# Modulation units beside the first FFN: three units of 256 columns per pair of tiles, products ahead of sums on GpSimd, and norms on three tile buffers

## The chip, the cores and the metric

The kernel runs on one core of a Trainium2 chip. The metric is the device time of one execution in microseconds (us).

## The reference

One layer of a diffusion backbone on 128 context tokens and 1024 latent tokens, model width 1024, everything in float32: a SwiGLU FFN at half weight, a token mixer (RWKV-7 scan in both directions plus a Fourier mix), a second SwiGLU FFN, and a final norm. Each sub-layer is normed and modulated by nine rows of 1024 values that come from a conditioning vector:

```
mod = (silu(c) @ ada_w + ada_b).reshape(9, 1024)         # once for context, once for latents
h = rmsnorm(x, norm_w[0]) * (1 + mod[1]) + mod[0]
x = x + 0.5 * mod[2] * swiglu(h, ffn1_w13, ffn1_w2)      # swiglu: (silu(a) * b) @ w2, a and b from h @ w13
h = rmsnorm(x, norm_w[1]) * (1 + mod[4]) + mod[3]
x = x + mod[5] * token_mixer(h)
h = rmsnorm(x, norm_w[2]) * (1 + mod[7]) + mod[6]
x = x + 0.5 * mod[8] * swiglu(h, ffn2_w13, ffn2_w2)
```

`ada_w` has 1024 x 9216 values, 37.7 MB. The hidden width of an FFN is 2816, 22 tiles of 128.

## The kernel before, in words

All activations lie transposed, features on partitions: x is 8 feature tiles (KT) by 1152 tokens, and the tokens are worked in NC = 3 chunks of 384 (CH). A float32 product is made of three reduced-precision products, so each operand is split into a high and a low part (`h_hi`, `h_lo`, `whi`, `wlo`, `g_hi`, `g_lo`).

**The FFN (`hidden_stage`)** goes over 11 pairs of hidden tiles. A pair has six steps (par, c), two tiles by three chunks: TensorE makes the up projection of a tile and chunk (48 matmuls, L759), ScalarE the activation (L821), VectorE the product `g` (L824), and the low parts. After the steps named in `DOWN`, (1, 1), (1, 2) and the next pair's (0, 0), TensorE makes the down projection of a chunk (L774), and VectorE adds it to x (L660). SP loads the weights, 512 KB per tile and kind.

**The opening (class `Opening`)** belongs to the first FFN. Sections 0 to 2 of the modulation (a section is one row of 1024 values, for both conditions) are made by TensorE from `ada_first` and `ada_third`: `rows_of` multiplies, ScalarE copies the rows, `turn` brings them onto partitions, and VectorE adds the bias (`add_section`, L458) and makes the scales. The sections 3 to 8 are made beside the FFN by GpSimd, in `sections`. They are cut into 24 units of 256 columns (QW). A unit has eight steps k, one per 128 rows of `ada_w`: a load of 128 x 256 values into one of two tiles (`ada_beside`, L418), a product with the conditioning column for both conditions (L432, 128 x 512), and for k > 0 a sum into the unit's accumulator (L441). The loads are issued by GpSimd itself, on its own queue. This is the loop:

```
product(n) -> acc or product tile; wait for its end; load(n + 2) into the tile just read; acc += product tile
```

There are four accumulators (`section_sum`), so unit u waits until unit u - 4 has been turned. When a unit is done GpSimd signals `unit_ready` (L444). In the pairs 3 to 8, TensorE turns four units per pair (`sum_up`, L329: the accumulators times a column of ones): two after its up projection (0, 2) and two after (1, 0), each after a wait for `unit_ready`; VectorE adds the bias after step (1, 0), and TensorE waits for that after (1, 1). After pair 8 VectorE makes the remaining scales and gates (`finish`). All queues are in order, and the order is written out by hand.

**The norm (class `Norm`; `Opening` has a version of its own).** Per chunk, squares are summed by TensorE with a matrix of ones (L140), ScalarE takes the root (L151), VectorE the reciprocal (L200). Then, tile by tile (24 tiles m, eight per chunk): VectorE makes `x_normed` (L205, in the opening L515), ScalarE `h_hi` (L162, L380) and GpSimd `h_full` (L178, L402) from it, and VectorE `h_lo`, their difference (L190, L495). `x_normed` and `h_full` have two tiles each, VectorE makes low tile m - 1 behind normed tile m, and the last low tile of a chunk comes before the next chunk's reciprocal. `Norm` is used for the mixer (n = 1, its projection is L1283) and the second FFN (n = 2).

Of the kernel before, what the change touches and what calls it, by code (L numbers as in the profile page):

```python
# [29 lines left out]
NORM_EPS = 1e-6  # L30
GN_EPS = 64e-5
# [62 lines left out]
class Norm:  # L94
# [3 lines left out]
    def __init__(self, kit, ctx, n, h_hi, h_lo):  # L98
# [3 lines left out]
        self.rms = buf("rms", [P, CH])  # L102
        self.inv = buf("inv_rms", [P, 2, CH])
        self.xn = buf("x_normed", [P, 2, CH])
        self.full = buf("h_full", [P, 2, CH])
        self.scratch_width = 13 * CH
# [37 lines left out]
    def scalar(self, act, split_weights):  # L144
        nc, kit = self.kit.nc, self.kit

        def root(c):
            act.wait_ge(self.stat_done, KT * (c + 1))
            if c:
                act.wait_ge(self.inv_ready, c)  # L150
            nc.scalar.activation(self.rms[:], kit.banks[4 + c][:, 0:CH], ACT.Sqrt, scale=1.0 / D,  # L151
                                 bias=kit.eps[:, 0:1]).then_inc(self.rms_ready, 1)
# [3 lines left out]
        for m in range(NC * KT):  # L156
# [4 lines left out]
            for cond, a, b in segments(c):  # L161
                ins = nc.scalar.activation(self.at(self.h_hi, k, c)[:, a:b], self.xn[:, m % 2, a:b], ACT.Identity,  # L162
                                           bias=kit.mod[:, 3 * self.n, k, cond:cond + 1],
                                           scale=kit.scale[:, self.n, k, cond:cond + 1])
# [4 lines left out]
    def pool(self, pool):  # L169
        nc, kit = self.kit.nc, self.kit  # L170
        self.squares(2, pool, 1)
        for m in range(NC * KT):
            c, k = divmod(m, KT)
            pool.wait_ge(self.xn_ready, m + 1)
            if m >= 2:
                pool.wait_ge(self.h_ready, m - 1)
            for cond, a, b in segments(c):
                ins = nc.gpsimd.tensor_scalar(self.full[:, m % 2, a:b], self.xn[:, m % 2, a:b],  # L178
# [4 lines left out]
    def vector(self, dve, split_weights):  # L183
        nc, kit = self.kit.nc, self.kit

        def low(m):
# [3 lines left out]
            nc.vector.tensor_tensor(self.at(self.h_lo, k, c), self.full[:, m % 2],  # L190
# [3 lines left out]
        for m in range(NC * KT):  # L194
            c, k = divmod(m, KT)
            if k == 0:
                if c:
                    low(m - 1)
                dve.wait_ge(self.rms_ready, c + 1)
                nc.vector.reciprocal(self.inv[:, c % 2], self.rms[:]).then_inc(self.inv_ready, 1)  # L200
                dve.wait_ge(self.inv_ready, c + 1)
            if m >= 2:
                dve.wait_ge(self.hi_ready, m - 1)
                dve.wait_ge(self.full_ready, m - 1)
            nc.vector.tensor_tensor(self.xn[:, m % 2], self.at(kit.x, k, c), self.inv[:, c % 2],  # L205
                                    ALU.mult).then_inc(self.xn_ready, 1)
            if k:
                low(m - 1)
        low(NC * KT - 1)
# [3 lines left out]
class Opening(Norm):  # L213
# [7 lines left out]
    SUMS = {(0, 2): (0, 1), (1, 0): (2, 3)}  # L221
    AT = 384
    TURN_BANK = (7, 4, 7)

    def __init__(self, kit, ctx, scratch, tag):
# [3 lines left out]
        with ExitStack() as before:  # L229
            self.first = before.enter_context(nc.sbuf_tensor("ada_first", [P, 2, 4, 2, D], F32))  # L230
        h_hi = ctx.enter_context(nc.sbuf_tensor(f"h_hi_{tag}", [P, KT, T], F32R))
# [7 lines left out]
        self.xn = buf("x_normed", [P, 2, CH])  # L239
        self.full = buf("h_full", [P, 2, CH])  # L240
        self.rows = self.sq[:].rearrange("p o b t -> p (o b t)")[:, 0:4 * 512].rearrange("p (s h x) -> p s h x", s=2, h=2)
# [17 lines left out]
    def beside(self, buf):  # L259
        self.acc, self.product = buf("section_sum", [P, 4, 2, self.QW]), buf("section_product", [P, 2, self.QW])  # L260
# [36 lines left out]
    def turn(self, pe, i):  # L297
        pe.wait_ge(self.S["mod_rows_ready"], i * 2 + 2)
        for mt in range(KT):
            mm = self.nc.tensor.matmul(self.kit.banks[self.TURN_BANK[i]][:, 2 * mt:2 * mt + 2],  # L300
                                       self.rows[:, i % 2, mt // 4, (mt % 4) * P:(mt % 4 + 1) * P], self.select[:],
# [3 lines left out]
    def tensor(self, pe):  # L305
# [15 lines left out]
    def sum_up(self, pe, i, quarters, x_added):  # L321

        pe.wait_ge(x_added, i * 24)
        for q in quarters:
            pe.wait_ge(self.S["unit_ready"], i * 4 + (q - 11))
            for mt in range(2):
                for cond in range(2):
                    at = self.AT + 2 * (2 * q + mt) + cond
                    mm = self.nc.tensor.matmul(self.kit.banks[7][:, at:at + 1], self.acc[:, q, cond, mt * P:(mt + 1) * P],  # L329
                                               self.kit.ones[:, 0:1], start=True, stop=True)  # L330
            mm.then_inc(self.S["unit_turned"], 1)
# [3 lines left out]
    def copy_rows(self, act, i, banks):  # L335
        for half in range(2):
            act.wait_ge(self.S["mod_rows_done"], 2 * i + half + 1)
            if i == 2:
                act.wait_ge(self.S["mod_turned"], 1)
            self.nc.scalar.activation(self.rows[:, i % 2, half], self.kit.banks[banks[half]][:], ACT.Copy)\  # L340
# [12 lines left out]
    def scalar(self, act, split_weights):  # L353
# [22 lines left out]
        for m in range(NC * KT):  # L376
            c, k = divmod(m, KT)
            act.wait_ge(self.xn_ready, m + 1)
            for cond, a, b in segments(c):
                ins = nc.scalar.activation(self.at(self.h_hi, k, c)[:, a:b], self.xn[:, m % 2, a:b], ACT.Identity,  # L380
# [7 lines left out]
    def pool(self, pool):  # L388
# [7 lines left out]
        for m in range(NC * KT):  # L396
            c, k = divmod(m, KT)
            pool.wait_ge(self.xn_ready, m + 1)
            if m >= 2:
                pool.wait_ge(self.h_ready, m - 1)  # L400
            for cond, a, b in segments(c):
                ins = nc.gpsimd.tensor_scalar(self.full[:, m % 2, a:b], self.xn[:, m % 2, a:b],  # L402
                                              kit.scale[:, 0, k, cond:cond + 1], kit.mod[:, 0, k, cond:cond + 1],
                                              ALU.mult, ALU.add)
            ins.then_inc(self.full_ready, 1)

    def sections(self, pool):
# [5 lines left out]
        units = [(i, q) for i in range(3, 9) for q in range(4)]  # L413

        def load(n):
            u, k = divmod(n, KT)
            i, q = units[u]
            pool.dma_start(self.raw[:, n % 2], self.kit.dram["ada_w"][i, k // 2, :, k % 2, q * QW:(q + 1) * QW])\  # L418
                .then_inc(self.unit_loaded[n % 2], 16)
        load(0)  # L420
        load(1)
        step = 0
        for u in range(len(units)):
            if u >= 4:
                pool.wait_ge(S["unit_turned"], u - 3)
            acc = self.acc[:, u % 4]
            for k in range(KT):
                n = KT * u + k
                pool.wait_ge(self.unit_loaded[n % 2], 16 * (n // 2 + 1))
                if step:  # L430
                    pool.wait_ge(S["unit_step"], step)
                nc.gpsimd.tensor_tensor(self.product[:] if k else acc,  # L432
                                        self.raw[:, n % 2:n % 2 + 1].broadcast_to([P, 2, QW]),
                                        self.silu[:, k].rearrange("p (c t) -> p c t", t=1).broadcast_to([P, 2, QW]),
                                        ALU.mult).then_inc(S["unit_step"], 1)
                step += 1
                pool.wait_ge(S["unit_step"], step)
                if n + 2 < KT * len(units):
                    load(n + 2)
                if k:  # L440
                    ins = nc.gpsimd.tensor_tensor(acc, acc, self.product[:], ALU.add).then_inc(S["unit_step"], 1)  # L441
                    step += 1
            pool.wait_ge(S["unit_step"], step)
            pool.sem_inc(S["unit_ready"], 1)  # L444
# [3 lines left out]
    def add_section(self, dve, i):  # L448
        nc, kit, S = self.nc, self.kit, self.S
        a = PACK["ada_b"][0]  # L450
        bias = kit.vec[:, a:a + 9 * KT].rearrange("p (i m c) -> p i m c", i=9, c=1)
        if isinstance(i, int):
            dve.wait_ge(S["mod_turned"], i + 1)
            out, bias, bank, at = kit.mod[:, i:i + 1], bias[:, i:i + 1], self.TURN_BANK[i], 0
        else:
            dve.wait_ge(S["unit_turned"], i * 4 - 8)
            out, bias, bank, at = kit.mod[:, bass.ds(i, 1)], bias[:, bass.ds(i, 1)], 7, self.AT
# [1808 lines left out]
```

## Time and profile before

| what | value |
|---|---|
| median of 3 runs | 3318.6 us (3316.32 to 3326.79) |
| the profiled execution, its own time | 3318.82 us |
| its span in the trace | 3317.0 us |
| mean granted TensorE clock | 0.95 of full |
| TensorE busy | 2978.8 us, 90% |
| VectorE, GpSimd, ScalarE busy | 1503.2, 877.9 and 770.0 us |
| HBM traffic | 79 GB/s over the span |

A row of the trace names a line of the kernel, the engine (PE is TensorE, PEld its weight loads, DVE VectorE, ACT ScalarE, POOL GpSimd, SP SyncE), what is written and read, a count and times. Idle time stands with what ended it: "<-POOLq L444" is a semaphore that GpSimd's queue raised on line 444. The granted clock is a share of TensorE's full clock.

### The profile page before, as it was taken

How to read it: one execution, taken by the hardware profiler on the slowest of the kernel's cores; microseconds unless marked ns; L12 is line 12 of the kernel's file. 1: busy time of each engine (PE TensorE's matmuls, PEld its weight loads, DVE VectorE, ACT ScalarE, POOL GpSimd, SP SyncE). 2: the span in 40 equal slices, each digit the busy share in tenths (PEclk: the TensorE clock that was granted, in tenths of full speed). 3: DMA queues.
4: the chain of work that ended last, by engine and by line, in shares of the span. 5: the costliest groups of instructions: out<-in, count | busy, mean ns of one | idle time of the engine just before them, and what ended most of it. 6: DMA issues, size and time to landing. Idle time of an engine off the chain costs nothing. (4 is left out here: it accounts for less than half of the span.)

```text
span 3317.0 us, 56526 instructions
## 1 busy us (share of the span) xinstructions
PE 2978.8 (90%) x23320; PEld 2816.9 (85%) x23320; DVE 1503.2 (45%) x2475; ACT 770.0 (23%) x1286; POOL 877.9 (26%) x870
## 2 busy tenths in 40 slices
PE   7999987679798799999599996979979999999998
PEld 4999987679797798999488873769969999999996
DVE  4543432333334436342487847334563343334334
ACT  4111101111012323443033333321141111111112
POOL 4821888888201201222112113012240000000000
PEclk8999988889899899999699998989999999999999
DMA  6211222221112143344544312242111111111111
GB/s 242 79 52 60 80 59 78 70 77 55 39 38 90 47 139 117 140 150 159 161 99 97 88 48 78 82 157 75 48 35 56 50 44 39 38 38 38 38 38 63
DMA packets 187989, 263.88 MB, mean 80 GB/s; under 512 B 80816, under 2 KB 136112, under 8 KB 186288
## 3 DMA queue, kind: packets, MB, share of 16 engines
q1 hardware_dynamic: 178608, 236.35, 22.0%
q0 software_dynamic: 9216, 25.18, 2.7%
q8 instruction: 122, 2.00, 0.3%
q14 instruction: 43, 0.35, 0.0%
HBM read 206.35 MB, written 55.12 MB: 79 GB/s over the span
## 5 line engine op out<-in xcount | busy, mean ns | idle before, releaser
L660 DVE SCALAR_TENSOR_TENSOR x<-bank,gate,x 128x128 f32<-128x128 f32 (+1 forms) x832 | 411.3, 515 | 210.0 <-PE bank L774 209.5
L824 DVE TENSOR_TENSOR g_ffn<-act_out_ffn,bank 128x384 f32<-128x384 f32 x132 | 73.1, 554 | 759.8 <-ACT act_out_ffn L821 759.8
L821 ACT ACTIVATE act_out_ffn<-bank 128x384 f32<-128x384 f32 x132 | 64.9, 492 | 1403.7 <-PE bank L759 1403.7
L759 PE MATMUL bank<-h_hi_ffn,wlo_a_ffn 128*128 128x384 f32 x1056 | 365.2, 346 | 19.7 <-DVE g_ffn L824 8.2
L759 PE MATMUL bank<-h_lo_ffn,whi_a_ffn 128*128 128x384 f32 x1056 | 362.5, 343 | 0.0
L759 PE MATMUL bank<-h_hi_ffn,whi_a_ffn 128*128 128x384 f32 x1056 | 362.4, 343 | 0.0
L759 PE MATMUL bank<-h_hi_ffn,whi_b_ffn 128*128 128x384 f32 x1056 | 355.3, 336 | 0.0
L759 PE MATMUL bank<-h_hi_ffn,wlo_b_ffn 128*128 128x384 f32 x1056 | 355.3, 336 | 0.0
L759 PE MATMUL bank<-h_lo_ffn,whi_b_ffn 128*128 128x384 f32 x1056 | 355.3, 336 | 0.0
L774 PE MATMUL bank<-g_hi_ffn,wlo_d_ffn 128*128 128x384 f32 x1056 | 353.0, 334 | 2.4 <-DVE g_lo_ffn L682 2.4
L774 PE MATMUL bank<-g_lo_ffn,whi_d_ffn 128*128 128x384 f32 x1056 | 352.8, 334 | 0.0
L774 PE MATMUL bank<-g_hi_ffn,whi_d_ffn 128*128 128x384 f32 x1056 | 352.8, 334 | 0.0
L1283 PE MATMUL bank<-h_hi_mix,wlo_in 128*128 128x384 f32 x840 | 290.6, 346 | 24.2 <-DVE h_lo_mix L190 18.0
L1283 PE MATMUL bank<-h_hi_mix,whi_in 128*128 128x384 f32 x840 | 283.6, 338 | 0.0
L1283 PE MATMUL bank<-h_lo_mix,whi_in 128*128 128x384 f32 x840 | 283.5, 338 | 0.0
L759 PEld LDWEIGHTS bank<-h_hi_ffn,wlo_a_ffn 128*128 128x128 f32 x1056 | 204.9, 194 | 22.1 <-issue 8.8
L441 POOL TENSOR_TENSOR section_sum_ffn<-section_sum_ffn,section_product_ffn 128x512 f32<-128x512 f32 x168 | 221.0, 1315 | 3.7
L759 PEld LDWEIGHTS bank<-h_lo_ffn,whi_a_ffn 128*128 128x128 f32 x1056 | 204.5, 194 | 0.0
L759 PEld LDWEIGHTS bank<-h_hi_ffn,whi_a_ffn 128*128 128x128 f32 x1056 | 203.9, 193 | 0.0
L774 PEld LDWEIGHTS bank<-g_hi_ffn,wlo_d_ffn 128*128 128x128 f32 x1056 | 198.2, 188 | 3.0 <-DVE g_lo_ffn L682 3.0
L759 PEld LDWEIGHTS bank<-h_hi_ffn,wlo_b_ffn 128*128 128x128 f32 x1056 | 198.3, 188 | 0.0
L759 PEld LDWEIGHTS bank<-h_hi_ffn,whi_b_ffn 128*128 128x128 f32 x1056 | 198.3, 188 | 0.0
(252 smaller groups left out, 5475.9 us busy)
## 6 DMA issues: line engine op xcount, KB each, us to landing
ada_beside_ffn<-in_ada_w POOLq DMA_DIRECT2D x192, 128.0 KB, 2.6
raw_a_ffn<-in_ffn_w SPq DMA_DIRECT2D x44, 512.0 KB, 4.7
raw_b_ffn<-in_ffn_w SPq DMA_DIRECT2D x44, 512.0 KB, 5.3
raw_d_ffn<-in_ffn_w SPq DMA_DIRECT2D x44, 512.0 KB, 3.6
raw_in<-in_w_in SPq DMA_DIRECT2D x35, 512.0 KB, 5.2
mix<-row_out SPq DMA_DIRECT2D x23, 576.0 KB, 3.1
sc_ar<-streams SPq DMA_DIRECT2D x36, 256.0 KB, 3.5
sc_bkv<-streams SPq DMA_DIRECT2D x36, 256.0 KB, 4.2
```

Of the source, the lines that this page charges most:

```text
L441: ins = nc.gpsimd.tensor_tensor(acc, acc, self.product[:], ALU.add).then_inc(S["unit_step"], 1)
L660: ins = nc.vector.scalar_tensor_tensor(xs, kit.banks[4 + d % 4][:, a:b], kit.gate[:, gate, d, cond:cond + 1], xs, ALU.mult, ALU.add)
L759: mm = nc.tensor.matmul(kit.banks[2 * slot + j][:, 0:CH], w[q][:, par, cols], v[:, k, toks], start=(k == 0 and m == 0), stop=(k == ku - 1 ...
L774: mm = nc.tensor.matmul(kit.banks[4 + d % 4][:, 0:CH], w["d"][:, par, cols], v[par][:, c], start=(par == 0 and m == 0), stop=(par == 1 and ...
L821: return self.nc.scalar.activation(out, a, ACT.Silu)
L824: self.nc.vector.tensor_tensor(g32, act_out, b, ALU.mult).then_inc(g32_ready, 1)
L1283: mm = nc.tensor.matmul(bank[3 * par + c][:, 0:CH], wt[:, par, cols], v[:, k, toks], start=(k == 0 and m == 0), stop=(k == KT - 1 and m == 2))
```

## The change

Beside the first FFN, three units per pair of tiles are turned instead of four, one each after the up projections (0, 1), (0, 2) and (1, 0), in the pairs 2 to 9 instead of 3 to 8. There are three accumulators instead of four and two product tiles instead of one. GpSimd's loop is written anew: in step n it makes product n, then sum n - 1, then waits for product n - 1 and issues load n + 1. VectorE adds six columns of the modulation per pair (`add_units`) in place of a section. In the opening, the rows of the first two sections have a buffer of their own, TensorE turns section 0 before it multiplies section 1, and VectorE makes the first three normed tiles and the weight splits ahead of the scales. All norms have three tiles of `x_normed` and `h_full` (the opening's third lies in the squares' buffer), and low tile m - 2, not m - 1, comes behind normed tile m; in `Norm` the chunk's last low tiles are no longer ahead of the next reciprocal, and the root writes into `inv_rms` itself. The core of the diff:

```diff
+DEEP, LAG = 3, 2
@@ Norm.scalar
-            if c:
-                act.wait_ge(self.inv_ready, c)
-            nc.scalar.activation(self.rms[:], kit.banks[4 + c][:, 0:CH], ACT.Sqrt, scale=1.0 / D,
+            if c >= 2:
+                act.wait_ge(self.xn_ready, KT * (c - 1))
+            nc.scalar.activation(self.inv[:, c % 2], kit.banks[4 + c][:, 0:CH], ACT.Sqrt, scale=1.0 / D,
@@ Norm.pool (the same in Opening.pool)
-            if m >= 2:
-                pool.wait_ge(self.h_ready, m - 1)
+            if m >= DEEP:
+                pool.wait_ge(self.h_ready, m - DEEP + 1)
@@ Norm.vector
             if k == 0:
-                if c:
-                    low(m - 1)
                 dve.wait_ge(self.rms_ready, c + 1)
...
-            if k:
-                low(m - 1)
-        low(NC * KT - 1)
+            if m >= LAG:
+                low(m - LAG)
+        for m in range(NC * KT - LAG, NC * KT):
+            low(m)
@@ Opening
-    SUMS = {(0, 2): (0, 1), (1, 0): (2, 3)}
+    SUMS = {(0, 1): 0, (0, 2): 1, (1, 0): 2}
+    PAIRS = (2, 10)
@@ Opening.tensor
         self.rows_of(pe, 0, (0, 1))
-        self.rows_of(pe, 1, (2, 3))
         pe.wait_ge(self.S["select_loaded"], 16)
         pe.wait_ge(self.rms_ready, 3)
         self.turn(pe, 0)
+        self.rows_of(pe, 1, (2, 3))
         self.turn(pe, 1)
@@ Opening.sum_up
-        for q in quarters:
-            pe.wait_ge(self.S["unit_ready"], i * 4 + (q - 11))
+        pe.wait_ge(self.S["unit_ready"], i * 3 + (j - 5))
@@ Opening.sections, the new loop
+        def product(n):
+            u, k = divmod(n, KT)
+            pool.wait_ge(self.unit_loaded[n % 2], 16 * (n // 2 + 1))
+            if k == 0 and u >= 3:
+                pool.wait_ge(S["unit_turned"], u - 2)
+            if n >= 2 and (n - 2) in summed:
+                pool.wait_ge(S["unit_step"], summed[n - 2])
+            nc.gpsimd.tensor_tensor(self.product[:, n % 2] if k else self.acc[:, u % 3],
...
+        def add(n):
+            u, k = divmod(n, KT)
+            if k:
+                pool.wait_ge(S["unit_step"], max(made[n], summed.get(n - 1, made[n - 1])))
+                nc.gpsimd.tensor_tensor(self.acc[:, u % 3], self.acc[:, u % 3], self.product[:, n % 2], ALU.add)\
+                    .then_inc(S["unit_step"], 1)
...
+            if k == KT - 1:
+                pool.wait_ge(S["unit_step"], step)
+                pool.sem_inc(S["unit_ready"], 1)
+        self.load_rows(pool, 0)
+        self.load_rows(pool, 1)
+        for n in range(total + 1):
+            if n < total:
+                product(n)
+            if n:
+                add(n - 1)
+            if 1 <= n < total - 1:
+                pool.wait_ge(S["unit_step"], made[n - 1])
+                self.load_rows(pool, n + 1)
@@ Opening.vector
+        for m in range(DEEP):
+            normed(m)
         self.add_section(dve, 0)
+        split_weights()
         self.add_section(dve, 1)
         dve.wait_ge(S["section_added"], 2)
         self.scales(0, S["scale_ready"])
-        split_weights()
...
+            low(m)
+            if m + DEEP < NC * KT:
+                normed(m + DEEP)
@@ hidden_stage, TensorE
-                with pe.Fori(1, 3) as i:
-                    pair(i)
-                with pe.Fori(3, 9) as i:
+                pair(1)
+                with pe.Fori(*opening.PAIRS) as i:
                     pair(i, beside=True)
-                with pe.Fori(9, pairs) as i:
-                    pair(i)
+                pair(pairs - 1)
```

## Rows read from the trace of the kernel before

**Rows 1.** The page: busy time, and the largest list of DMA issues.

```profile
PE 2978.8 (90%) x23320; PEld 2816.9 (85%) x23320; DVE 1503.2 (45%) x2475; ACT 770.0 (23%) x1286; POOL 877.9 (26%) x870
...
ada_beside_ffn<-in_ada_w POOLq DMA_DIRECT2D x192, 128.0 KB, 2.6
```

**Rows 2.** Windows over single pairs, first FFN: each engine's busy time (count).

```profile
core 0: us, PE busy (x) PEld busy (x) DVE busy (x) ACT busy (x) POOL busy (x), PEclk, DMA share, GB/s
261.30:340.40 79.10, 79.10 (x466) 79.10 (x465) 32.02 (x51) 11.79 (x18) 16.00 (x17) 1.00 0.16 49
340.40:440.10 99.70, 82.97 (x466) 82.88 (x466) 37.91 (x51) 11.83 (x19) 85.80 (x88) 0.90 0.25 74
867.50:943.40 75.90, 75.90 (x434) 75.90 (x434) 29.62 (x56) 11.81 (x19) 0.00 (x0) 1.00 0.12 41
```

**Rows 3.** TensorE's waits: us in total, times, longest.

```profile
PE bank L329 <- POOLq L444: 114.9, 5, 25.8
```

**Rows 4.** Timeline of ScalarE, first FFN: start, us, what, idle before.

```profile
235.85 0.49 ACT L821 ACTIVATE act_out_ffn<-bank 128x384 f32<-128x384 f32 x1 [13.97 <-PE bank L759]
...
320.19 0.49 ACT L821 ACTIVATE act_out_ffn<-bank 128x384 f32<-128x384 f32 x1 [5.81 <-PE bank L759]
...
340.42 0.49 ACT L821 ACTIVATE act_out_ffn<-bank 128x384 f32<-128x384 f32 x1 [6.58 <-PE bank L759]
...
867.53 0.49 ACT L821 ACTIVATE act_out_ffn<-bank 128x384 f32<-128x384 f32 x1 [33.62 <-PE bank L759]
```

**Rows 5.** Timeline of GpSimd in the section loop.

```profile
321.02 1.04 POOL L432 TENSOR_TENSOR section_sum_ffn<-ada_beside_ffn,cond_silu 128x512 f32<-128x512 f32 x1 [127.57 <-PE bank L329]
...
354.82 0.58 POOL L418 DMA_DIRECT2D ada_beside_ffn<-in_ada_w  x1 [0.30 <-POOL section_product_ffn L432]
355.42 1.30 POOL L441 TENSOR_TENSOR section_sum_ffn<-section_sum_ffn,section_product_ffn 128x512 f32<-128x512 f32 x1
356.86 1.04 POOL L432 TENSOR_TENSOR section_product_ffn<-ada_beside_ffn,cond_silu 128x512 f32<-128x512 f32 x1
```

**Rows 6.** Timeline of GpSimd: the loop's first loads and product.

```profile
83.52 1.27 POOL L418 DMA_DIRECT2D ada_beside_ffn<-in_ada_w  x2 [0.97 <-DVE h_lo_ffn L495]
86.26 1.59 POOL L432 TENSOR_TENSOR section_sum_ffn<-ada_beside_ffn,cond_silu 128x512 f32<-128x512 f32 x1 [1.48 <-DMA ada_beside_ffn<-in_ada_w]
```

**Rows 7.** Line L418 in two windows of one load each.

```profile
DMA to landing us min/median/max: 2.6/2.6/2.6
...
DMA to landing us min/median/max: 6.2/6.2/6.2
```

**Rows 8.** GpSimd's groups: count | busy us, mean ns | idle before.

```profile
L441 POOL TENSOR_TENSOR section_sum_ffn<-section_sum_ffn,section_product_ffn 128x512 f32<-128x512 f32 x168 | 221.0, 1315 | 3.7
L432 POOL TENSOR_TENSOR section_product_ffn<-ada_beside_ffn,cond_silu 128x512 f32<-128x512 f32 x168 | 188.2, 1120 | 27.9 <-DMA ada_beside_ffn<-in_ada_w 7.2
...
L432 POOL TENSOR_TENSOR section_sum_ffn<-ada_beside_ffn,cond_silu 128x512 f32<-128x512 f32 x24 | 25.5, 1064 | 134.8 <-PE bank L329 127.6 <-POOL section_sum_ffn L441 5.8 <-DMA ada_beside_ffn<-in_ada_w 1.5
```

**Rows 9.** Timeline: TensorE's last unit; the first FFN's end on VectorE.

```profile
854.88 1.87 PE L329 MATMUL bank<-ones,section_sum_ffn 128*128 128x1 f32 x8 [23.74 <-POOLq L444]
...
1054.16 0.62 DVE L660 SCALAR_TENSOR_TENSOR x<-bank,gate,x 128x384 f32<-128x384 f32 x1 [0.43 <-PE bank L774]
```

**Rows 10.** Norms: two waits; two tiles on GpSimd; a reciprocal.

```profile
PE bank L1283 <- DVE h_lo_mix L190: 18.0, 2, 9.8
...
PE bank L759 <- DVE g_ffn L824: 8.2, 2, 5.3
...
77.39 2.33 POOL L402 TENSOR_SCALAR h_full_n<-x_normed_n,scale,mod 128x384 f32<-128x384 f32 x2 [0.50 <-DVE x_normed_n L515]
...
1082.15 2.54 DVE L200 RECIPROCAL inv_rms_n<-rms_n 128x384 f32<-128x384 f32 x1
```

**Rows 11.** Timeline, opening: second weight split, first h_hi tiles.

```profile
44.92 1.22 DVE L652 TENSOR_TENSOR wlo_b_ffn<-raw_b_ffn,whi_b_ffn 128x1024 fp32r<-128x1024 f32 x1
...
46.70 1.86 ACT L380 ACTIVATE h_hi_ffn<-x_normed_n,mod,scale 128x128 fp32r<-128x128 f32 x4 [4.91 <-DVE x_normed_n L515]
```

More of the change, by code:

```diff
@@ L101, in __init__ @@
         self.sq = buf("square", [P, 3, 2, CH])
-        self.rms = buf("rms", [P, CH])
         self.inv = buf("inv_rms", [P, 2, CH])
-        self.xn = buf("x_normed", [P, 2, CH])
-        self.full = buf("h_full", [P, 2, CH])
-        self.scratch_width = 13 * CH
+        xn, full = buf("x_normed", [P, DEEP, CH]), buf("h_full", [P, DEEP, CH])
+        self.xn, self.full = ([v[:, i] for i in range(DEEP)] for v in (xn, full))
+        self.scratch_width = (8 + 2 * DEEP) * CH
         self.sq_ready = [kit.sem(f"sq_ready_{o}_n{n}") for o in ("act", "dve", "pool")]
@@ L230, in __init__ @@
             self.first = before.enter_context(nc.sbuf_tensor("ada_first", [P, 2, 4, 2, D], F32))
+            rows = before.enter_context(nc.sbuf_tensor("mod_rows", [P, 2, 2, D // 2], F32))
         h_hi = ctx.enter_context(nc.sbuf_tensor(f"h_hi_{tag}", [P, KT, T], F32R))
@@ L319, in third_turn, with sum_up @@
         self.turn(pe, 2)
-    def sum_up(self, pe, i, quarters, x_added):
+    def sum_up(self, pe, i, j, x_added):
         pe.wait_ge(x_added, i * 24)
-        for q in quarters:
-            pe.wait_ge(self.S["unit_ready"], i * 4 + (q - 11))
[L326 to L331, printed above, removed]
+        pe.wait_ge(self.S["unit_ready"], i * 3 + (j - 5))
+        for mt in range(2):
+            for cond in range(2):
+                at = self.AT + 4 * j + 2 * mt + cond
+                mm = self.nc.tensor.matmul(self.kit.banks[7][:, at:at + 1], self.acc[:, j, cond, mt * P:(mt + 1) * P],
+                                           self.kit.ones[:, 0:1], start=True, stop=True)
+        mm.then_inc(self.S["unit_turned"], 1)
     def copy_rows(self, act, i, banks):
@@ L337, in copy_rows @@
             act.wait_ge(self.S["mod_rows_done"], 2 * i + half + 1)
-            if i == 2:
-                act.wait_ge(self.S["mod_turned"], 1)
-            self.nc.scalar.activation(self.rows[:, i % 2, half], self.kit.banks[banks[half]][:], ACT.Copy)\
+            self.nc.scalar.activation(self.rows[i][:, half], self.kit.banks[banks[half]][:], ACT.Copy)\
                 .then_inc(self.S["mod_rows_ready"], 1)
@@ L412, in sections @@
         pool.wait_ge(S["silu_ready"], 4)
-        units = [(i, q) for i in range(3, 9) for q in range(4)]
-        def load(n):
+        total = self.UNITS * KT
+        step, made, summed = 0, {}, {}
+        def product(n):
+            nonlocal step
             u, k = divmod(n, KT)
[L417 to L435, printed above, removed]
+            pool.wait_ge(self.unit_loaded[n % 2], 16 * (n // 2 + 1))
@@ L436, in sections @@
+            step += 1
+            made[n] = step
+        def add(n):
+            nonlocal step
+            u, k = divmod(n, KT)
[3 more added lines that the diff above has]
+                    .then_inc(S["unit_step"], 1)
                 step += 1
+                summed[n] = step
+            if k == KT - 1:
                 pool.wait_ge(S["unit_step"], step)
-                if n + 2 < KT * len(units):
-                    load(n + 2)
@@ L786, in pair @@
                         if opening and (early or beside) and (par, c) == (1, 1):
[L787 removed]
+                            pe.wait_ge(opening.S["section_added"], 3 if early else i + 2)
                         if (par, c) in DOWN:
```

109 lines of the change are left out of this document (55 added, 54 removed).

## The prediction

> **What bounds the kernel now.** I read five views, in this order. The page's busy table says that TensorE is busy 90% of the span, and its list of DMA issues that GpSimd starts 192 loads of 128 KB, which land in a median of 2.6 us [rows 1]. The windows over single pairs of tiles of the first FFN then show where TensorE is not full: a pair without section work takes 75.9 us at full granted clock, the pair at 261.3 takes 79.1 with its 16 small section matmuls, and the pair that starts at 340.4 takes 99.7 us, with only 83 us of matmul, GpSimd busy for 85.8 of it and a granted clock of 0.90 [rows 2]. The waits name the cause: TensorE waited 5 times, 114.9 us in all, for GpSimd's signal that a unit (256 modulation columns) is ready [rows 3]. The fourth view, the activation that follows each up projection, gives the price on the path: five such pairs lie between 340.42 and 867.53, 527.1 us, where 5 x 79.1 = 395.6 would do [rows 4]. So 131.5 us are lost; 115 are wait, the rest is TensorE at the lower clock after each wait. The last view is GpSimd itself: it had to wait until 321.02 for an accumulator, and from there it worked without rest to 854.9, 20 units in 533.9 us, 26.7 us a unit [rows 5, 9]. Four units a pair are 106.8 us, more than 79.1: in this stretch GpSimd sets the end.
>
> **The section loop, part by part.** Before, one step of a unit is: product 1.04 us, 0.30 until its end is seen, issue of a load 0.58, sum 1.30, 0.14 to the next product: 3.38 us [rows 5]. The load issued in step n is read in step n+2, 5.4 us after its issue (two steps less product and wait), so a landing of 2.6 us is hidden. The change reorders this: product n, sum n-1, then the load of n+1, and then, as the next instruction on the same in-order queue, product n+1, which reads what that load brings. The two tiles are still there, but only one load is in flight and nothing runs beside it; queued behind the waiting product are sum n-1, which is ready, and the next issue. What this removes is the 0.30 us wait; what it adds is the landing, less the issue time inside it.
>
> The landing as the queue sees it: the first load was issued at 83.52 and the product that reads it began at 86.26, 2.74 us later, with another load right behind it [rows 6]. Median landing 2.6 plus about 0.12 for the signal is 2.7. Single loads vary: 141 windows with one load each, from 321 on, run from 2.5 to 6.2 us (most are 2.6; the first of them and the slowest are shown [rows 7]), with a mean of 2.81; I take the slow ones for those that meet a weight load. GpSimd issues less densely in the new loop, so fewer of them collide: I take 2.73, with the signal 2.85. The products average 1.11 and the sums 1.31 us, a little above the single rows [rows 8]; I take 1.10 and 1.31. The gap between a sum and an issue that waits for an older product isn't in the trace: between 0.02 us (issue to sum) and 0.30 us (product to issue) [rows 5]; I take 0.05, as nothing has to drain, nearest to the first.
>
> A step with a sum: 1.10 + 0.14 + 1.31 + 0.05 + 2.85 = 5.45 us; a unit has seven. The eighth has no sum but the 0.27 us until the unit's last sum is seen (5.8 us over 22 units [rows 8]): 1.10 + 0.05 + 2.85 + 0.27 = 4.27. A unit: 7 x 5.45 + 4.27 = 42.4 us. From below, with single-row durations and 2.70: 7 x (1.04 + 0.14 + 1.30 + 0.02 + 2.70) + 4.03 = 40.4. From above, with a gap of 0.30, 2.95 and the averages: 7 x 5.81 + 4.6 = 45.3.
>
> The Trainium skill, DMA: Bandwidth & Descriptors, section Anatomy of one DMA, puts a load issued by GpSimd at 2.0 us fixed plus bytes over 436 GB/s, an estimate of 2.3 us for 128 KB; with it in place of 2.73 a unit would be 39.0 us and the kernel would take 3435. The trace has a median of 2.6 for the same load, so the trace decides.
>
> **Where this lands.** Three units a pair cost 127 us against some 78 us of TensorE work (75.9 plus 12 small matmuls), so from pair 3 on GpSimd is the bound in all seven pairs. GpSimd starts at about 79 (83.52 less 4 [rows 6]), finishes its first three units by about 206 and then waits for an accumulator, as before. It becomes free once TensorE has turned unit 0 in pair 2, after the second up projection: at 235.85 + 0.83 (product at 321.02 against activation at 320.19, one pair later) less the 4 us that the opening gains (below), 232.7 [rows 4, 5]. From there 21 units follow without rest, since an accumulator comes free about 60 us after each pair's third unit, well inside the 127: 232.7 + 21 x 42.4 - 1.1 (the last step loads nothing) = 1122.0, against 854.9 for the last unit before. Between the last unit and the stage's end lay 1054.8 - 854.9 = 199.9 us [rows 9]: the rest of pair 8 and two pairs. In the new order the last unit is due in pair 9, so one pair of 75.9 us less follows [rows 2]. Net: 1122.0 - 854.9 - 75.9 = +191.2 us. The 131.5 us that the spreading over eight pairs was to free are inside this sum: they come back as longer waits in seven pairs. The number of small matmuls is the same, 24 groups, and cancels.
>
> Break-even stands at a unit of 33.5 us (26.7 before, 42.4 now): each microsecond of a unit is worth 21 us. Behind TensorE's wait for a unit stand the rest of the pair's products; VectorE's addition of the turned units to the modulation waits with it, and through the buffers ScalarE and SP's weight loads. None of these is late on its own afterwards.
>
> **The norms.** With two buffers a pair of tiles costs GpSimd 2.33 us of work and 0.50 of waiting for VectorE [rows 10]; with three the 0.50 goes, though VectorE's four instructions need about 2.4: 0.2 us saved per tile in chunks 1 and 2, 3.2 us per norm. Chunk 0 is bound by GpSimd's two pieces per tile, and gains nothing. In the opening VectorE does its first normed tiles and the weight splits before the scales are ready; the second split ended at 46.14 and the first h_hi tile began at 46.70 [rows 11]. But TensorE's second set of rows now starts after the first turn, and the scales wait for the splits: I take 1 us of gain, bounds -1 and 2. Opening: 4 us. In the two later norms the last two low tiles of a chunk come behind the next chunk's 2.54 us reciprocal [rows 10] and two steps, about 4.7 us later. What hides this is TensorE's own wait: 18.0 us for h_lo in the mixer's projection and 8.2 us for the first g tiles [rows 10]. Without this cover it would cost twice 4.7. I take 1.9 us of gain in the mixer and 1.5 in the second FFN, together 3.4, bounds -5 and +10.
>
> **Sum.** The profiled execution took 3318.82 us (span 3317.0), the median of the three runs is 3318.6, the same. 3318.8 + 191.2 - 3.4 = 3506.6; I say 3507.
>
> **Rivals.**
> Loads stay hidden. Then a step is 1.10 + 0.14 + 1.31 + 0.05 + 0.58 = 3.2 us, a unit 7 x 3.2 + 2.0 = 24.3, three units 73 us, less than 78, and TensorE doesn't wait: 3318.8 - 131.5 - 7.4 = 3180, faster. For it speaks that two load tiles remain; against it, that the order of issue leaves nothing between a load and its reader on an in-order queue. Chance 0.04. The Trainium skill, Trainium Kernel Development and Optimization, section Best Practices, says that double-buffering overlaps DMA with compute; by that rule alone this case would be the forecast.
>
> The load is exposed, but for less: under 33.5 us a unit, that is under 1.7 us between issue and product, the change is no loss; at 30 us it gives 3246. No load in the trace lands in under 2.5 us. Chance 0.01.
>
> Collisions. A load that meets weight loads took up to 6.2 us [rows 7]; if these spread over half of the loads at 4.5 us, the mean grows by 0.9, a unit by 7, and the time is 3658. TensorE now waits longer, with its weight loads already done in the wait, which speaks against more collisions. Chance 0.06.
>
> The forecast, exposed loads with a unit of 40.4 to 45.3 us: 3507 - 42 = 3465 to 3507 + 61 = 3568, chance 0.89. The range is 3463 to 3562: the unit's bounds, with a little of the norms' below and the last of the top left out; the rivals and what is left out come to 2 in 10. A measurement of this kernel tells 0.3%, 10 us, from no change. Faster 0.05, same 0.01, slower 0.94.
>
> **What the profile would show.** GpSimd's products wait for their load in nearly all 192 steps, some 2 us each, about 400 us in all; the units come every 42 us from about 233 to 1122; TensorE's wait for the unit signal grows from 115 to about 300 us with a granted clock near 0.8 in these pairs; the pairs from the fourth on take 127 us; the first FFN ends near 1246. Wrong would be few waits for the load, a sum that runs beside a landing load, or pairs of 78 us.

## The result, and the profile after

The changed kernel takes 3463.6 us (median of 4 runs, 3457.9 to 3471.5), against 3322.7 us for the kernel before in the same comparison. The ratio is 1.0426, with a 95% interval of 1.0394 to 1.0457: slower by 141 us. The forecast was 3507 with a range of 3463 to 3562; the measured time lies just inside its lower end, and one of the four runs lies below it. The profiled execution took 3471.5 us, the longest of the four.

From the page of the changed kernel: the span, the busy times, the granted clock in 40 slices, and the load of the modulation weights.

```profile
span 3469.7 us, 56439 instructions
...
PE 3002.1 (87%) x23320; PEld 2834.6 (82%) x23320; DVE 1482.0 (43%) x2477; ACT 770.1 (22%) x1286; POOL 870.6 (25%) x870
...
PEclk9999877987887989999979998899999999999999
...
ada_beside_ffn<-in_ada_w POOLq DMA_DIRECT2D x192, 128.0 KB, 2.6
```

The work is the same as in [rows 1]: TensorE is busy for 3002 us instead of 2979, the loads number 192 and land in 2.6 us. The clock row dips to 7 and 8 in most of the slices 4 to 12 (counted from 0), which hold the pairs 3 to 9 of the first FFN; the few dips behind them (slices 14, 20, 24 and 25) have their like in the kernel before. The time was lost in the first FFN, as the next windows show. Windows over pairs of the changed kernel (the last of them is the last pair, without section work), in answer to [rows 2]:

```profile
core 0: us, PE busy (x) PEld busy (x) DVE busy (x) ACT busy (x) POOL busy (x), PEclk, DMA share, GB/s
375.70:495.40 119.70, 83.82 (x458) 83.18 (x457) 31.47 (x51) 11.78 (x18) 65.00 (x70) 0.83 0.17 53
495.40:617.80 122.40, 84.08 (x458) 83.44 (x458) 31.12 (x51) 11.80 (x19) 66.55 (x70) 0.82 0.17 51
1101.70:1177.60 75.90, 75.90 (x434) 75.90 (x433) 28.44 (x55) 10.90 (x18) 0.00 (x0) 1.00 0.05 15
```

A pair with section work now takes 119.7 to 122.4 us, where [rows 2] has 99.7, for the same 82 to 84 us of matmul. The last pair takes 75.9 us as before. GpSimd is busy for only 65 us of each, so it is not short of work time: it waits. The waits (us in total, times, longest), in answer to [rows 3]:

```profile
POOL section_product_ffn L433 <- DMA ada_beside_ffn<-in_ada_w: 381.4, 167, 5.2
...
PE bank L333 <- POOLq L451: 252.4, 13, 32.8
...
POOL section_sum_ffn L433 <- DMA ada_beside_ffn<-in_ada_w: 47.2, 23, 2.3
```

The products wait for their load in 167 + 23 of the 192 steps, 428.6 us in all; in the kernel before it was 8.7 us [rows 8]. TensorE's wait for finished units went from 114.9 to 252.4 us. It never waited for the first unit of a pair; in the pairs 3 to 9 it waited 27 to 33 us for the third, and from pair 4 on about 6.7 us for the second. One step of GpSimd's loop, in answer to [rows 5]:

```profile
351.20 1.03 POOL L433 TENSOR_TENSOR section_product_ffn<-ada_beside_ffn,cond_silu 128x512 f32<-128x512 f32 x1 [2.21 <-DMA ada_beside_ffn<-in_ada_w]
352.20 1.25 POOL L445 TENSOR_TENSOR section_sum_ffn<-section_sum_ffn,section_product_ffn 128x512 f32<-128x512 f32 x1
353.40 0.58 POOL L412 DMA_DIRECT2D ada_beside_ffn<-in_ada_w  x1
356.17 1.03 POOL L433 TENSOR_TENSOR section_product_ffn<-ada_beside_ffn,cond_silu 128x512 f32<-128x512 f32 x1 [2.19 <-DMA ada_beside_ffn<-in_ada_w]
```

The sum starts as the product ends, the issue as the sum ends, and then the engine stands still until the load has landed: 2.77 us from issue to product, of which 0.58 are the issue itself. This step is 4.97 us, where the old one was 3.38. The first product after the wait for an accumulator, the last unit on TensorE and the last instruction of the first FFN, in answer to [rows 5, 9]:

```profile
235.17 1.03 POOL L433 TENSOR_TENSOR section_sum_ffn<-ada_beside_ffn,cond_silu 128x512 f32<-128x512 f32 x1 [31.78 <-PE bank L333]
...
1088.59 1.66 PE L333 MATMUL bank<-ones,section_sum_ffn 128*128 128x1 f32 x7 [27.07 <-POOLq L451]
...
1212.46 0.62 DVE L685 SCALAR_TENSOR_TENSOR x<-bank,gate,x 128x384 f32<-128x384 f32 x1 [0.43 <-PE bank L796]
```

So 21 units took 1088.6 - 235.2 = 853.4 us, 40.6 us each, and the first FFN ends at 1213.1 instead of 1054.8: 158.3 us later. The whole span grew by 3469.7 - 3317.0 = 152.7 us, so everything behind the first FFN gave back 5.6.

### The profile page after: what moved, and what is told of

Same layout as the page of the kernel before. It is cut to its first block and busy times, and to the rows that moved or that the text cites. A ratio compares the mean times of both kernels' runs of the same rounds, so it can differ in the third digit from the quotient of the medians.

```text
span 3469.7 us, 56439 instructions
## 1 busy us (share of the span) xinstructions
PE 3002.1 (87%) x23320; PEld 2834.6 (82%) x23320; DVE 1482.0 (43%) x2477; ACT 770.1 (22%) x1286; POOL 870.6 (25%) x870
## 5 line engine op out<-in xcount | busy, mean ns | idle before, releaser
L781 PE MATMUL bank<-h_hi_ffn,wlo_a_ffn 128*128 128x384 f32 x1056 | 373.1, 353 | 16.8 <-DVE h_lo_ffn L518 6.9
L433 POOL TENSOR_TENSOR section_product_ffn<-ada_beside_ffn,cond_silu 128x512 f32<-128x512 f32 x168 | 182.1, 1084 | 381.4 <-DMA ada_beside_ffn<-in_ada_w 381.4
L333 PE MATMUL bank<-ones,section_sum_ffn 128*128 128x1 f32 x192 | 34.7, 302 | 252.4 <-POOLq L451 252.4
L333 PEld LDWEIGHTS bank<-ones,section_sum_ffn 128*128 128x128 f32 x192 | 34.5, 265 | 256.5 <-POOLq L451 256.5
```

The lines of the kernel that those rows point to most:

```text
L433: nc.gpsimd.tensor_tensor(self.product[:, n % 2] if k else self.acc[:, u % 3], self.raw[:, n % 2:n % 2 + 1].broadcast_to([P, 2, QW]), self ...
L781: mm = nc.tensor.matmul(kit.banks[2 * slot + j][:, 0:CH], w[q][:, par, cols], v[:, k, toks], start=(k == 0 and m == 0), stop=(k == ku - 1 ...
```

## The experiments

Two questions: is it the exposed landing that costs, and by the slope that the forecast states (21 us per microsecond of a unit); and what are the norms worth. The ratios are against the kernel before, run in turn with each.

**A third load tile.** The loop and its order stay; `ada_beside` gets a third tile, a third load goes out ahead of the loop, and the load issued in step n is n + 2.

```diff
-        self.raw = buf("ada_beside", [P, 2, self.QW])
+        self.raw = buf("ada_beside", [P, 3, self.QW])
...
-            if 1 <= n < total - 1:
+            if 1 <= n < total - 2:
                 pool.wait_ge(S["unit_step"], made[n - 1])
-                self.load_rows(pool, n + 1)
+                self.load_rows(pool, n + 2)
```

> The changed kernel with a third load tile: load n+2 is issued where load n+1 was, so two loads are in flight. Theory (the exposed landing of the loads is what costs): a step shrinks from 4.98 to product 0.99 + sum 1.21 + issue 0.58 = 2.8 us, a unit from 40.6 to about 23.5, three units take 70 us, less than a pair's 78.1 of TensorE work; TensorE's waits for units and the products' waits for loads go, and the first FFN ends near 920 instead of 1213: about 3170 us. Rival (three accumulators and three units per pair hold GpSimd back, whatever the loads do): the time stays above 3400. Rival (the load is exposed to other DMA traffic, not to its own issue order): the products still wait over 200 us in all.

Measured: 3171.1 us (3169.2 to 3171.7), ratio 0.955 (0.9527 to 0.9573), faster than both kernels. A step of its loop on GpSimd, and a window over one pair (columns as above):

```profile
271.99 0.58 POOL L412 DMA_DIRECT2D ada_beside_ffn<-in_ada_w  x1
272.59 1.05 POOL L433 TENSOR_TENSOR section_product_ffn<-ada_beside_ffn,cond_silu 128x512 f32<-128x512 f32 x1
273.59 1.29 POOL L445 TENSOR_TENSOR section_sum_ffn<-section_sum_ffn,section_product_ffn 128x512 f32<-128x512 f32 x1
274.82 0.58 POOL L412 DMA_DIRECT2D ada_beside_ffn<-in_ada_w  x1
```

```profile
340.00:418.10 78.10, 78.10 (x458) 78.10 (x458) 40.36 (x51) 11.91 (x18) 64.73 (x68) 1.00 0.26 77
```

The step is 2.83 us (271.99 to 274.82), since the product starts 0.02 us after the issue: its load was issued a step earlier. The pair takes 78.1 us at full granted clock. TensorE has no wait for a unit in its list any more; it is GpSimd that waits now, mostly for free accumulators (79.5 us of it ahead of the turns of pair 2):

```profile
POOL section_sum_ffn L433 <- PE bank L333: 112.1, 7, 79.5
...
POOL section_product_ffn L433 <- DMA ada_beside_ffn<-in_ada_w: 33.2, 31, 3.0
```

Both rivals fall: three accumulators and three units a pair keep TensorE waiting for nothing once the load is hidden, and other DMA traffic leaves 33 us of waits, not 200.

**The load where it was.** The loop of before in the changed kernel, with its two load tiles.

```diff
-        for n in range(total + 1):
-            if n < total:
-                product(n)
-            if n:
-                add(n - 1)
-            if 1 <= n < total - 1:
-                pool.wait_ge(S["unit_step"], made[n - 1])
-                self.load_rows(pool, n + 1)
+        for n in range(total):
+            if n:
+                pool.wait_ge(S["unit_step"], step)
+            product(n)
+            if n + 2 < total:
+                pool.wait_ge(S["unit_step"], made[n])
+                self.load_rows(pool, n + 2)
+            add(n)
```

> The changed kernel with the loop of before (product n, wait for its end, load n+2, sum n) on its three accumulators and three units a pair; two load tiles. Theory: a unit costs 26.2 to 26.7 us as before, three take 79 to 80 us against 78.1 of TensorE work, so GpSimd and TensorE are nearly in balance: 3170 to 3185 us, within 15 us of the kernel with the third load tile. Rival (accumulators and spreading): above 3400. It would show that spreading alone is worth about 150 us against before.

Measured: 3174.2 us (3168.7 to 3175.7), ratio 0.9557 (0.9533 to 0.9582), as expected, and the same as with the third tile within the scatter. A unit is (788.3 - 233.75) / 21 = 26.4 us. The new order of products and sums therefore gained nothing on the path: with a hidden load GpSimd has time to spare in either order. What is left as the gain over the kernel before, 147 us, comes from the spreading over eight pairs: about 138 us once the 8 us of the norms alone (below) and the 1.6 us of the opening are taken off. That is a subtraction, near the 131.5 us of the forecast; the spreading by itself was not run.

**The load ahead of the sum.** Two tiles, load n + 1 issued after product n, so that the sum runs beside the landing.

```diff
             if n < total:
                 product(n)
-            if n:
-                add(n - 1)
             if 1 <= n < total - 1:
                 pool.wait_ge(S["unit_step"], made[n - 1])
                 self.load_rows(pool, n + 1)
+            if n:
+                add(n - 1)
```

> The changed kernel with load n+1 issued after product n and ahead of sum n-1, so that the sum runs beside the landing. Theory: a step is product 0.99 + 2.77 from issue to product = 3.76 us, a unit about 31 us with disturbances, below the break-even of 33.5 but still more than a third of a pair: 21 x (40.6 - 31) = 200 us less than the changed kernel, about 3260 us. The products still wait about 1 us each for their load, some 190 us in all. Rival (a threshold: either the load is hidden or it isn't): near 3463 or near 3170.

Measured: 3284.3 us (3283.2 to 3293.2), ratio 0.990 (0.9872 to 0.9928). Its loop on GpSimd, and its waits:

```profile
348.60 0.58 POOL L412 DMA_DIRECT2D ada_beside_ffn<-in_ada_w  x1
349.20 1.29 POOL L445 TENSOR_TENSOR section_sum_ffn<-section_sum_ffn,section_product_ffn 128x512 f32<-128x512 f32 x1
351.35 1.04 POOL L433 TENSOR_TENSOR section_product_ffn<-ada_beside_ffn,cond_silu 128x512 f32<-128x512 f32 x1 [0.85 <-DMA ada_beside_ffn<-in_ada_w]
```

```profile
POOL section_product_ffn L433 <- DMA ada_beside_ffn<-in_ada_w: 192.9, 167, 4.4
...
PE bank L333 <- POOLq L451: 92.3, 7, 15.6
```

From issue to product it is again 2.75 us, but 1.29 of them are the sum. A unit is (909.9 - 235.48) / 21 = 32.1 us, 8.5 less than in the changed kernel; 21 x 8.5 = 179 us, and the two medians differ by 179.3. The rival, a threshold, falls: the time follows the unit's length. The kernel is on the near side of the break-even that the forecast put at 33.5 us, and is 37 us (1%) faster than the one before. My size for the unit, 31, was 1.1 us short, which is the 24 us between 3260 and 3284.

**Before, with only the load moved.** The kernel before, four units a pair and one product tile; load n + 1 comes after sum n.

```diff
                 step += 1
-                pool.wait_ge(S["unit_step"], step)
-                if n + 2 < KT * len(units):
-                    load(n + 2)
                 if k:
+                    pool.wait_ge(S["unit_step"], step)
                     ins = nc.gpsimd.tensor_tensor(acc, acc, self.product[:], ALU.add).then_inc(S["unit_step"], 1)
                     step += 1
+                if 1 <= n < KT * len(units) - 1:
+                    load(n + 1)
```

> The kernel of before, four units a pair and one product tile, with only the place of the load moved: load n+1 after sum n instead of load n+2 ahead of it. Theory: a step is 1.04 + 0.1 + 1.28 + 2.75 = 5.2 us, a unit about 42, GpSimd bound for 20 units: 20 x (42 - 26.7) = 306 us more than before, about 3625 us. Rival (spreading or the product's lead is what costs): near 3320.

Measured: 3586.6 us (3585.7 to 3597.0), ratio 1.0814 (1.0783 to 1.0844). Its waits:

```profile
POOL section_product_ffn L432 <- DMA ada_beside_ffn<-in_ada_w: 369.6, 167, 5.7
PE bank L329 <- POOLq L444: 367.7, 15, 37.2
```

A unit is (1129.5 - 322.4) / 20 = 40.4 us, 13.7 more than before; the 20 units take 807.1 us instead of 533.9, 273 more, and the medians differ by 265. The loss comes from the place of the load alone. I had put the unit at 42, which was 1.6 us too high.

**Two tiles in the norms** (on the kernel with the third load tile). `Norm` keeps its new order, with two tiles and a lead of one; the opening is left as it is.

```diff
+NORM_DEEP, NORM_LAG = 2, 1
...
-        xn, full = buf("x_normed", [P, DEEP, CH]), buf("h_full", [P, DEEP, CH])
+        xn, full = buf("x_normed", [P, NORM_DEEP, CH]), buf("h_full", [P, NORM_DEEP, CH])
```

> The kernel with the third load tile, and in class Norm (mixer and second FFN) two tiles of x_normed and h_full instead of three and a lead of one low tile instead of two, the rest of the new order kept. Theory (the third norm tile is worth the 0.50 us per two tiles that GpSimd waited): stretch from the first square of the second FFN's norm to ScalarE's table load goes from 50.1 back by about 2.6 us, the whole kernel by about 5 us, 3171 to 3176. Rival (the gain of the norms came from the reciprocal that no longer waits for the last low tile): the stretch stays at 50 us.

Measured: 3180.9 us (3169.0 to 3186.3), ratio 0.9581 (0.9562 to 0.9599), which doesn't tell it from 0.955 (0.9527 to 0.9573). The stretch does. ScalarE's first square of the second FFN's norm and its table load, first with three tiles (the third load tile's run), then with two:

```profile
2274.53 0.94 ACT L128 ACTIVATE square_n<-x 128x384 f32<-128x384 f32 x2 [16.56 <-PEq L82]
...
2324.62 1.28 ACT L842 ACT_TABLE_LOAD   x1
```

```profile
2274.02 0.94 ACT L129 ACTIVATE square_n<-x 128x384 f32<-128x384 f32 x2 [16.55 <-PEq L83]
...
2327.65 1.28 ACT L843 ACT_TABLE_LOAD   x1
```

The stretch is 50.1 us with three tiles and 53.6 with two: 3.5 us, more than the 2.6 expected. It lies on TensorE's path: its first product on chunk 2, which waits for a `g` that VectorE makes behind the last low tile, comes 53.0 us after the first square with three tiles and 56.1 with two (56.0 in the kernel before).

From here on the kernel before, run in turn with these kernels, took 3317.3 us; it took 3321.7 beside the kernel with the third load tile. So the kernels built on the latter, this one and two below, can be set against its 3171.1 us only by the ratios, whose intervals overlap; the stretches decide.

**The norm class of before** (on the kernel with the third load tile).

```diff
-class Norm:            # of the changed kernel
+class Norm:            # of the kernel before; Opening unchanged
```

(The whole class is exchanged; the fence only names it, here and in the next experiment.)

> The kernel with the third load tile, and class Norm (mixer and second FFN) as before; the opening keeps its three tiles. Theory: the stretch in the second FFN is 53.5 us again as in the kernel before, 3.4 us more than 50.1, and the mixer's about the same amount more; the kernel takes 5 to 8 us more, about 3178. Rival: no difference in the time, as TensorE's waits of 5 to 7 us per norm cover both.

Measured: 3176.2 us (3175.1 to 3183.7), ratio 0.9581 (0.9566 to 0.9595), and the stretch in the second FFN is 2325.53 - 2271.91 = 53.6 us. On two tiles the new order and the old one give the same stretch, so the order gains nothing without the third tile; whether it gains anything with it is the last run's question. The time is longer as expected, by 5 us in the medians and by 10 by the ratios (0.9581 against 0.955), but the intervals overlap.

**The norms alone.** The kernel before with class `Norm` of the changed kernel.

```diff
+DEEP, LAG = 3, 2
...
-class Norm:            # of the kernel before
+class Norm:            # of the changed kernel
```

> The kernel before with class Norm of the changed kernel alone (mixer and second FFN); opening, units and loop of GpSimd as before. Theory: 5 to 7 us less than before, about 3315, inside what separates single runs; in the second FFN the stretch from first square to table load is 50.1 instead of 53.5 us. Rival (the two late low tiles of a chunk cost what the third tile gains): the stretch stays at 53.5.

Measured: 3309.1 us (3304.7 to 3316.6, 12 runs), ratio 0.9974 (0.9965 to 0.9984): 8 us faster (5 to 12 by the interval), small, but told from nothing. The stretch is 2462.09 - 2411.92 = 50.2 us, so the rival falls.

**The low tiles ahead of the reciprocal** (on the kernel with the third load tile).

```diff
             if k == 0:
+                if c:
+                    for j in range(m - LAG, m):
+                        low(j)
                 dve.wait_ge(self.rms_ready, c + 1)
...
-            if m >= LAG:
+            if k >= LAG:
                 low(m - LAG)
```

> The kernel with the third load tile, and in class Norm the last two low tiles of a chunk ahead of the next chunk's reciprocal. Theory (the chain through reciprocal and last tile sets the end, TensorE's earlier start on a chunk is slack): each of two reciprocals starts about 1.3 us later, the second FFN's stretch is 2.6 us longer than 50.1 and the kernel about 5 us slower, 3176. Rival (TensorE's wait for a chunk's low tiles sets the end): TensorE starts chunk 0 about 4 us earlier and the kernel is up to 5 us faster, 3166.

Measured: 3180.8 us (3176.9 to 3183.4), ratio 0.9584 (0.9572 to 0.9597). ScalarE's stretch, and two of TensorE's first products of the second FFN (chunks 0 and 2):

```profile
2276.97 0.94 ACT L128 ACTIVATE square_n<-x 128x384 f32<-128x384 f32 x2 [16.55 <-PEq L82]
...
2329.36 1.28 ACT L845 ACT_TABLE_LOAD   x1
```

```profile
2303.29 0.44 PE L785 MATMUL bank<-h_hi_ffn,wlo_a_ffn 128*128 128x384 f32 x1 [1.36 <-DVE h_lo_ffn L190]
...
2331.88 0.66 PE L785 MATMUL bank<-h_hi_ffn,wlo_a_ffn 128*128 128x384 f32 x1 [4.43 <-DVE g_ffn L848]
```

The stretch is 52.4 us, 2.3 more than 50.1. TensorE starts on chunk 0 at 26.3 us after the first square instead of 29.2 (2303.69 in the run with the third load tile), and yet on chunk 2 at 54.9 instead of 53.0 (2327.57). The early start is slack, the chain through the reciprocals sets the end: those of chunks 1 and 2 start 26.2 and 40.2 us after the first square instead of 24.6 and 37.6. Of the 3.5 us that three tiles gain in the changed order, 1.2 are left when the low tiles come first: the whole gain needs both the third tile and the place behind the reciprocal.

## Why the prediction was right, point by point

**The bound.** Right. GpSimd set the pace in all seven pairs from pair 3 on, its products waited for their loads, TensorE waited for the units. That the place of the load alone does it is shown from both sides: moved in the kernel before it costs 265 us, and a third tile or the old place in the changed kernel takes back 289 to 293.

**The unit.** Forecast 42.4 us, measured 40.6, just above the lower bound of 40.4. This term was mis-sized, and it is nearly all of the difference to the profiled execution, which took 3471.5 us, 35 less than the 3506.6 of the sum: the last unit came 33.4 us earlier than forecast (36 us less for the 21 units, 2.5 us more for the start), 0.5 us more followed it in the first FFN, and what lies behind gave back 5.6 us instead of 3.4. The other 8 us to the median of 3463.6 are scatter between executions (3457.9 to 3471.5), and that the median still lies 0.6 us inside the range is luck.

Within a unit, the means over the 21 units, from start to start in the timeline, show what was mis-sized:

| part | forecast, us | mean measured, us | per unit |
|---|---|---|---|
| product to the sum behind it | 1.10 + 0.14 = 1.24 | 1.05 | 7 |
| product to issue, where no sum lies between | 1.10 + 0.05 = 1.15 | 0.98 | 1 |
| sum to issue, the ends of units included | 1.36 + 0.27 / 7 = 1.40 | 1.40 | 7 |
| issue to the next product | 2.85 | 2.82 (median 2.65) | 8 |

So 7 x 0.19 + 0.17 = 1.5 of the 1.8 us lie between a product and what follows it, nearly all of it in the gap and not in the product's own time. The 0.14 us between two computing instructions were taken over from the old loop, where the second always waits for the end of the first; in the new loop the sum starts as the product ends (352.20 against 351.20 + 1.03), and the same holds between sum and issue. The wait for the load, the term that the forecast rests on, was right: the landing took 2.74 us in the mean, where I had taken 2.73. The step shown above, 4.97 us, is shorter than the mean of these parts, 5.27: the mean holds the ends of units, and products and sums that took up to 2 us. At the end of a unit the issue comes 0.6 us after the last sum (13.3 us over 22 times), where I had 0.27; the other gaps behind a sum, shorter than the 0.05 that I took, make that good.

**The start.** Forecast 232.7, measured 235.2. The opening gained less than 4 us. ScalarE's table load behind the norm, at 81.82 in the kernel before, and its activation in pair 2, which [rows 4] has at 235.85:

```profile
79.81 1.28 ACT L841 ACT_TABLE_LOAD   x1
...
234.27 0.49 ACT L841 ACTIVATE act_out_ffn<-bank 128x384 f32<-128x384 f32 x1 [13.95 <-PE bank L781]
```

The table load comes 2.0 us earlier, the activation of pair 2 only 1.6. I had taken GpSimd's 2.33 us per two tiles as fixed and counted only the removed waits. On three tiles nothing waits, but GpSimd's own instructions grow. In the mixer's norm, eight tiles in a row, and the group of whole tiles:

```profile
1244.96 10.56 POOL L178 TENSOR_SCALAR h_full_n<-x_normed_n,scale,mod 128x384 f32<-128x384 f32 x8 [2.43 <-DVE x_normed_n L203]
...
L178 POOL TENSOR_SCALAR h_full_n<-x_normed_n,scale,mod 128x384 f32<-128x384 f32 x32 | 43.0, 1357 | 9.7 <-DVE x_normed_n L203 9.7
```

A whole tile takes 1.36 us where it took 1.13 in the kernel before; the pace went from 1.41 to 1.32 us per tile, not to 1.2. In the opening itself a whole tile went from 1.13 to 1.39 us. With two tiles in the new order of `Norm` it takes 1.18 and in the old order 1.12 (fifth and sixth experiment), so it is the third tile that lengthens it.

**What follows the last unit.** Forecast 199.9 - 75.9 = 124.0 us, measured 1213.1 - 1088.6 = 124.5. Right.

**The later norms.** Forecast a gain of 3.4 us for both. The kernel before with the new `Norm` alone gained 8 us (5 to 12), so this term was too small, within its bounds. In the trace of the changed kernel the second FFN alone gave 53.5 - 50.0 = 3.5 us (forecast 1.5). In the mixer the part from the first normed tile to the last low tile went from 44.2 to 41.5 us, 2.6 less, but the part ahead of it, squares to first normed tile, from 10.1 to 13.2. The instructions of that part are the same in both kernels, but for the tile that the root is written to. TensorE's products with the ones, changed kernel first, then the kernel before:

```profile
1216.42 9.12 PE L140 MATMUL bank<-square_n,ones 128*128 128x384 f32 x18 [0.60 <-DVE square_n L130]
```

```profile
1058.13 6.07 PE L140 MATMUL bank<-square_n,ones 128*128 128x384 f32 x18 [0.59 <-DVE square_n L130]
```

The same 18 instructions took 9.1 us at a granted clock of 0.72 (window from 1213 to 1225), and 6.1 at full clock. In the traces of the other runs this part took 10.4 and 11.0 us with the old `Norm`, and 11.0 to 11.8 with the new one. One trace each doesn't tell whether this has to do with the change; what decides the clock there was not tried, and the cause stays open. The cover that I named for the late low tiles (TensorE's waits) held in the second FFN, by the last experiment: they cost nothing there.

**The weighed page.** The estimate from the Trainium skill, DMA: Bandwidth & Descriptors, section Anatomy of one DMA, 2.3 us a load, would have put the kernel at 3435. The loads landed in a median of 2.6 us in both kernels; the measured time is in the forecast's range and above that estimate, though nearer to it than the landing warrants, because the gaps between the loads were shorter than I took them.

**The rivals.** The 3180 us that the rival with hidden loads gave is about what the kernel reaches once its loads are hidden: 3171 and 3174. The rival that stands by the rule of double-buffering in the Trainium skill (Trainium Kernel Development and Optimization, section Best Practices) did not come: two tiles were there, but with the load issued right ahead of its reader they overlap nothing. The rival with less than 1.7 us between issue and product fell too: no load landed in under 2.5 us. The collisions rival did not come either: the slowest landing was 5.7 us against 6.2 before, and the mean 2.74, where the rival needed 0.9 more.

**What the profile would show.** The products' wait (about 400 us forecast, 428.6 measured), the pairs (127 forecast, 120 to 122 measured), TensorE's wait (about 300 forecast, 252.4 measured) and the clock (near 0.8 forecast, 0.82 to 0.83 measured) came in kind. The first FFN ended at 1213, where 1246 was forecast. TensorE's wait is smaller mostly by the shorter units, 3 x 1.8 us in each of seven pairs, 38 of the 48 us.

## What to carry to other kernels

Two buffers hide a load only as far as the engine has work between the load's issue and its reader. Here some 2.7 us pass between the two: with nothing between them the kernel takes 3464 us, with a sum of 1.3 us 3284, with a whole step 3174. When a loop is reordered to take a short wait out, follow each load from its issue to the instruction that reads it in the new order of the queue, and count what stands between. Then find which engine has time to spare over the stretch: here one microsecond of a unit was worth 21 us while GpSimd set the pace, and next to nothing once it didn't (3174 us at a unit of 26.4, 3171 with the shorter steps of the third load tile). The best versions found are the changed kernel with a third load tile, at 3171 us, and, the same within the scatter, the changed kernel with the load in its old place, which needs no third tile.

## What the runs showed of the hardware that was not expected

- On GpSimd, an instruction that doesn't wait for the one just ahead of it starts as that one ends (sum at 352.20 behind a product of 1.03 us from 351.20); with a wait on it the gap is 0.08 us (sum at 341.26 behind a product from 340.15 of 1.03 us in the fourth experiment) to 0.14 (product behind a sum [rows 5]), and 0.30 for an issue behind a product [rows 5].
- GpSimd's pass over a tile of 128 x 384 grows from 1.13 to 1.36 us once a third tile takes away the waits between its tiles, so the pace per tile gained 0.09 us. That it is VectorE's work, now beside it all the time, that stretches the passes was argued from the trace and not tried.
- In the first FFN the pairs with waits for units have a granted clock of 0.82 to 0.83, and the loss lies right behind the waits: after the wait of 32.8 us that ends at 363.5 and after the one of 6.7 us that ends at 442.0, windows of 3 us (from 365.2 and 443.9) have a granted clock of 0.50, the lower level, and the matmuls start 0.32 us apart; from 369.4 on they start 0.17 us apart again, and a window from 378 has 1.00. While GpSimd sets the pace this lengthens nothing, since the next unit comes still later; this is read from the order of the waits and was not tried by itself.
